# Spacing of the wide weight units in the first phase of an eight-core encoder-layer kernel

**Profile.** How to read it: one execution, slowest core, us unless ns; L and a number is a source line. 1 busy time by engine, 2 the same in 40 slices (tenths; PEclk the granted TensorE clock), 3 DMA queues, 4 the chain that set the end, 5 groups by cost and what they waited for, 6 DMA issues and landing times.

```text
span 973.4 us, 9770 instructions; the slowest of 8 cores (965.6 to 973.4 us)
## 1 busy us (share of the span) xinstructions
PE 794.8 (82%) x3876; PEld 367.0 (38%) x3876; DVE 264.2 (27%) x588; ACT 216.5 (22%) x396; POOL 31.2 (3%) x64
## 2 busy tenths in 40 slices
PE   3899999999999999999978777776767676666665
PEld 1667555566444555555323221222222222121111
DVE  1662552524266333232321121111111111000001
ACT  1541432445232232232100111111111111000000
POOL 1000001112000000001000000000000000000000
PEclk8999999999999999999999999999999999999999
DMA  8999999899999999999999999999999999999993
GB/s 257 324 340 338 337 333 339 269 312 319 325 343 341 339 339 341 335 335 340 339 339 338 315 338 341 339 344 334 343 342 337 340 339 340 333 336 345 340 328 121
DMA packets 47877, 318.15 MB, mean 327 GB/s; under 512 B 5824, under 2 KB 6287, under 8 KB 11480
## 3 DMA queue, kind: packets, MB, share of 16 engines
q1 hardware_dynamic: 46168, 312.12, 95.4%
q0 software_dynamic: 1664, 5.41, 1.7%
HBM read 315.69 MB, written 1.82 MB: 326 GB/s over the span
## 4 chain that ended last, share of the span: by engine, by line
DMA 57%; PE 37%; DVE 2%; SPq 2%; ACT 1%; issue 1%; DVEq 0%; ACTq 0%
DMA w_raw<-in_w_pairs 39%; PE bank L632 36%; DMA w_raw_more<-in_w_pairs 15%; DMA w_raw<-in_w 2%; PE bank L635 1%; SPq L596 1%; DVE w_lo L1181 1%; ACT w_hi L963 1%; SPq L601 0%; SPq L588 0%; DVE mem_row_rms L1243 0%; DVE score L1423 0%; DVE score L1411 0%; DVE top L1421 0%; DVE mem_kT L1271 0%
## 5 line engine op out<-in xcount | busy, mean ns | idle before, releaser
L632 PE MATMUL bank<-w_raw,x_own_gained 128*45 128x512 f32 x660 | 159.0, 609 | 10.4 <-DMA w_raw<-in_w 10.4
L632 PE MATMUL bank<-w_raw,h_gained 128*45 128x512 f32 x480 | 116.8, 607 | 52.3 <-DMA w_raw<-in_w_pairs 50.4
L1181 DVE TENSOR_TENSOR w_lo<-w_raw,w_hi 128x1024 fp32r<-128x1024 f32 (+1 forms) x75 | 88.6, 1187 | 167.2 <-ACT w_hi L963 166.1
L963 ACT CAST w_hi<-w_raw 128x1024 fp32r<-128x1024 f32 (+1 forms) x75 | 75.6, 1014 | 139.0 <-DMA w_raw<-in_w_pairs 102.9
L632 PE MATMUL bank<-w_raw,y_product 128*43 128x512 f32 x272 | 65.3, 600 | 34.4 <-DMA w_raw<-in_w_pairs 34.3
L1330 DVE SCALAR_TENSOR_TENSOR conv<-u,conv_cols,conv 128x43 f32<-128x43 f32 x88 | 17.3, 260 | 224.8 <-ACTq L1062 224.8
L632 PE MATMUL bank<-w_hi,x_hi 128*128 128x512 f32 (+2 forms) x192 | 74.0, 386 | 4.9 <-DVE w_lo L1181 4.7
L632 PEld LDWEIGHTS bank<-w_raw,h_gained 128*45 128x45 f32 x480 | 26.8, 121 | 129.4 <-DMA w_raw<-in_w_pairs 62.4
L632 PEld LDWEIGHTS bank<-w_raw,x_own_gained 128*45 128x45 f32 x660 | 36.4, 121 | 88.7 <-issue 69.0
L632 PE MATMUL bank<-w_hi,x_lo 128*128 128x512 f32 (+2 forms) x192 | 69.4, 361 | 0.0
L632 PE MATMUL bank<-w_lo,x_hi 128*128 128x512 f32 (+2 forms) x188 | 68.0, 362 | 0.0
(11 more groups left out here) (294 smaller groups left out, 842.3 us busy)
## 6 DMA issues: line engine op xcount, KB each, us to landing
w_raw<-in_w_pairs SPq DMA_DIRECT2D x232, 1024.0 KB, 19.6
w_raw_more<-in_w_pairs SPq DMA_DIRECT2D x26, 1024.0 KB, 23.2
w_raw_late<-in_w_pairs SPq DMA_DIRECT2D x22, 1024.0 KB, 18.1
w_raw<-in_w SPq DMA_DIRECT2D x20, 512.0 KB, 14.6
w_raw<-in_w SPq DMA_DIRECT2D x8, 344.0 KB, 9.7
x_raw<-in_xT SPq DMA_DIRECT2D x2, 1024.0 KB, 20.4
mem_raw<-in_memT SPq DMA_DIRECT2D x3, 512.0 KB, 18.8
cache_mem_kT<-in_cache_mem_kT POOLq DMA_DIRECT2D x1, 1024.0 KB, 11.2
```

The source lines that it names most:

```text
L632: return pe.matmul(out, lhsT, rhs, start=first, stop=last)
L963: act.copy(whi[:, n % NH, 0:FLOATS[u]], raw_of(u)).then_inc(s.w_hi, 1)
L1181: dve.tensor_tensor(lo_of(u), raw_of(u), f32(whi[:, n % NH, 0:FLOATS[u]]), ALU.subtract).then_inc(s.w_lo, 1)
```

**Timings so far.**

- time, median of 3 runs: 974.36 us (973.99 to 974.80)
- profiled execution: 975.15 us, span of its slowest core 973.4 us
- spans of the cores: 965.6 to 973.4 us
- busy share of the span: PE 82%, PEld 38%, DVE 27%, ACT 22%, POOL 3%
- moved by DMA: 318.15 MB, mean 327 GB/s
- chain that ended last: DMA 57%, PE 37%, DVE 2%, SyncE's queue 2%, the rest 2%

**Reference program.**

```python
mkv = rmsnorm(mem_prompt, g_mem[l]) @ w_mem_kv[l]
xn = rmsnorm(x, g_mix)
(mq, mk, mv, mo, mi, mf, aq, ak, av, iq, ik, iw, cq, gt) = split_in(xn @ w_in)
...
proj = jnp.einsum('btnc,ncd->btnd', branches, w_branch)
gates = jax.nn.sigmoid(gt.reshape(B, T, N_BRANCH, D_MODEL))
merged = jnp.sum(gates * proj, axis=2)
h = x + merged @ w_out
...
u = rmsnorm(h, g_ffn) @ w_up
# causal depthwise conv of width 3 over u, then gate and value
y = (jax.nn.silu(gate) * val) @ w_down
```

**Change tried.**

`mixed` no longer releases wide units one at a time and at the end of each own job. It appends two of them together, as soon as the share of own units done has made two due (rounded at 0.75). The totals of each group stay as they are. With the shares above that puts two or three own units between twos in the first group, four in the second, three or four in the third, and six or seven in the last. All else that is derived from the order (places, pairs of loads, banks, the units that steps stand behind) is worked out anew by the same code.

```diff
@@ -110,12 +110,9 @@
         for n in range(j.length):
             order.append(j)
             done += 1
-            due = int(done * share + (0.99 if n == j.length - 1 else 0.25))
-            if n == j.length - 1 and done > 0:
-                due = max(due, taken + 1)
-            while taken < min(due, len(others)):
-                order.append(others[taken])
-                taken += 1
+            if int(done * share + 0.75) >= taken + 2:
+                order += others[taken:taken + 2]
+                taken += 2
     return order + others[taken:]
```

**Predicted.** The prediction took the weight stream (DMA) to bound the kernel, with TensorE setting the pace only at about 120 to 255 us. Saved switches of 3.0 us less some 0.5 us gave 974.4 - 2.5 = 971.9 us, range 967.5 to 977.

**After the run.** Slower: a run takes 1.1% more time than it did.

The changed kernel took 986.15 us (median of 4; three executions at 986.06 to 986.23, one at 1008.59) against 974.17 us before: a ratio of 1.0113, 95% interval 1.0091 to 1.0134. It is slower, by some 1.1%. Ratios leave out executions of a slower kind (one die over 1% longer than the other at a lower clock, or over 1.5% above the fastest of the same kernel), so they can differ by 0.1% from the quotient of the medians given, while medians and counts of executions leave out nothing.

A forecast was written before the change was run, and what follows sets the result against it.

The forecast's parts named there:

- The price of the switches: First two groups on TensorE: 0.19 us per round trip between own and wide units, 16 fewer, 3.0 us saved.
- a stall of 4 us: At 175 to 200 us DMA has nothing to do for a while: share 0.84, about 4.0 us lost.
- The gain itself: Whole kernel: 3.0 us of saved switches, some 0.5 us given back to waiting steps, 2.5 us taken off.
- The sum, 974.4 - 2.5 us: Whole kernel: 974.4 us less 2.5 us gives 971.9 us; chance of faster 0.43.
- the chain of waits: Between about 120 and 255 us it runs through TensorE alone; in most other slices DMA is busy throughout.
- The other side: Up to 255 us, uncovered steps in long own runs put TensorE 3 us further behind: about 977 us; slower 0.25.

**Why the prediction was wrong.**

**The outcome in one line.** The change made the kernel 1.1% slower (986.15 us against 974.17 us) because the first three twos of mem_k units (units 4 to 15) bring the granted TensorE clock of at least one pair of neighbouring cores down, in the profiled executions to 0.81 from 43 or 47 us to about 206 us. (A wide unit, as those of mem_k, is multiplied with all 256 rows in three products; an own unit with the core's 45 rows. A pair is called fallen when both of its cores have a mean granted clock below 0.97.) With those twelve units alone put back, all else of the change kept, it took 966.96 us against 968.94 us of the kernel before (ratio 0.9972) and no pair fell in 4 executions. With those twelve units alone changed in the kernel before, it took 985.52 us (ratio 1.0163) and a pair fell in 6 of 6. The changed kernel on the same chip took 982.69 us (ratio 1.0122), with a fallen pair in 5 of 5.

**The price of the switches: right, where the clock holds.** The prediction said that a round trip between own and wide units costs TensorE 0.19 us, and that halving the switches fills a stall of 4 us before 200 us. On a core that keeps its clock four own and two wide units went from 9.58 to 9.49 us with 0.12 us of another step inside, so 0.21 us were saved, and the DMA share at 175 to 200 us went up to 0.98 to 1.00. Two terms were sized a little too high. The 4 us were read from the slowest core, with a DMA share of 0.84; the eight cores had 0.84 to 0.98. And the kernel before already has some wide units side by side, so its first two groups make 30 round trips and the changed ones 16: 14 fewer and not 16, 2.7 us and not 3.0. The gain itself, 2.5 us by the prediction, shows where no pair fell: with the twelve units put back and all else in twos the time was 2.0 us lower (966.96 against 968.94 us), with twos in the later groups alone 1.5 us (967.58 against 969.05 us).

**The step that failed: durations at a clock taken as given.** The sum, 974.4 - 2.5 us, used times of products read at a granted clock of 1.00 and carried them over into the new order; a change of the clock stood in it at nothing, without a reason, and was no rival either. The order itself moved the clock. At 0.81 the products of a wide unit start every 0.26 us and not 0.23, and four own units take 4.34 us and not 3.57:

```profile
118.14 0.55 PE L629 MATMUL bank<-w_hi,mem_hi 128*128 128x512 f32 x1
118.52 0.43 PE L629 MATMUL bank<-w_hi,mem_lo 128*128 128x512 f32 x1
118.79 0.43 PE L629 MATMUL bank<-w_lo,mem_hi 128*128 128x512 f32 x1
...
124.66 4.41 PE L629 MATMUL bank<-w_raw,x_own_gained 128*45 128x512 f32 x16
129.00 0.55 PE L629 MATMUL bank<-w_hi,mem_hi 128*128 128x512 f32 x1
```

This round of two wide and four own units on core 3 of the changed kernel, with no other step in it, takes 129.00 - 118.14 = 10.86 us, where the same round takes 9.49 - 0.12 = 9.37 us on the core at 1.00, and the load of six units takes 6 x 0.524 MB / 339 GB/s = 9.28 us. TensorE, just level with DMA before, is now the slower of the two through the whole mem_v stage. Between 125 and 225 us DMA moved 6.3 MB less on the slowest core than on the fastest of the same execution, 18.6 us at 339 GB/s, and their spans differ by 20.0 us.

**A reading that was too narrow.** The prediction had the chain of waits run through TensorE alone only between 120 and 255 us. In the kernel before it also runs through TensorE from 41 to 59 us and from 66 to 100 us, in the mem_k products, which is where the clock falls in the changed kernel.

**How it shows.** The two cores below belong to one execution of the changed kernel and run the same program (busy PE, PEld, DVE, ACT, POOL; clock; DMA share; GB/s). Core 3, then core 5:

```profile
175.00:200.00 25.00, 24.60 (x104) 13.98 (x102) 7.31 (x10) 5.89 (x11) 3.91 (x7) 0.81 0.81 234
```
```profile
175.00:200.00 25.00, 24.40 (x136) 14.89 (x136) 13.31 (x20) 13.62 (x20) 8.65 (x12) 1.00 1.00 318
```

Busy time is equal, 24.60 and 24.40 us; what was done in it is not, 104 matmul records against 136. A busy share says nothing of this; the clock column does.

**The other side named the wrong cause.** The prediction's way to a slower kernel was exposed steps in long runs of own units, with 977 us. Up to 480 us TensorE waited 7.5 us in all for low parts of the weights on core 3 of the changed kernel and 12.9 us on core 5 (4.6 us on core 5 of the kernel before), and core 5 is the one that ended first, at 964.3 us. Wide units dealt singly without the one at each job's end took 968.32 us (ratio 0.9994), and twos in the three later groups alone 967.58 us (ratio 0.9973, interval 0.9943 to 1.0002). Neither run shows a price for such waits.

**Why 1.1% and not the mean of the cores.** The metric is the slowest core. The changed kernel had a fallen pair in 9 of 9 executions (4 and 5, in two sets of runs) but only 19 of 36 pairs fell; the kernel before had one in 7 of 45 executions on the three chips of the experiments. A fall on one pair of four is enough to set the time: in the changed kernel, and in the one with the twelve units alone changed, a pair with a mean clock of 0.94 to 0.97, as in all profiled falls, ended some 9 to 24 us behind the other cores of its execution. The kernel before was not free of it: its executions with a fallen pair took 981 us and more. Seven executions, two of them of the changed kernel and two of the kernel before, ended at 1008 to 1023 us with pairs at a mean clock of 0.80 to 0.92. None of these was profiled, so that they are the same fall is not shown; without them the changed kernel still has a fallen pair in 7 of 7 and the kernel before in 5 of 43.

**The level and its reach.** The clock of the fallen cores was 0.81, and it fell on pairs: the pair 2 and 3 in one profile, 0 and 1 with 4 and 5 in another, 0 and 1 with 6 and 7 in the third, while the other pair of the same die stood at a mean of 0.98 to 0.99. The page TensorE: Matmul & The Clock Gate of the Trainium skill (Part 1: The HAM clock gate) describes a peak-current limiter that takes the clock of a whole die to 13/16, 81.2%, once three of its cores run dense matmuls. The level agrees with the 0.81 of these traces. The reach does not, and the measurement decides. That the limit is one of current is the page's statement; no run here shows it.

**What stays open.** In units 4 to 15 the first and second two without the third gave 968.0 us and a fallen pair in 3 of 10 executions, the third alone 966.87 us and 1 of 11, against 2 of 19 of the kernel before on that chip; all three together gave 6 of 6 on another chip. Which property of these twelve units counts was not settled. Idle time in front of them is not enough. At 32 to 36 us TensorE was busy for 0.14 to 2.20 of 4.00 us in the three profiles with a fall, over all cores, and for 2.34 to 4.00 us in the kernel before, with the twelve units put back and with the third two alone; but it was busy for only 0.54 to 1.41 us with the first and second two, and for 0.16 to 1.94 us in the execution with twos in the first group alone that kept its clock, and no pair fell in these two profiles. Why one pair of cores falls in an execution and another doesn't stays open too.

**What to carry to other kernels.**

When a reordering puts TensorE's work closer together, read the granted clock per core and stretch before you read anything else, and count the executions in which it falls, since the slowest core decides. A kernel whose TensorE is just level with DMA has no room for a clock of 0.81. Try the new order without its first few units: here twos everywhere but in units 4 to 15 was the one order whose whole interval lay below the kernel before (0.9954 to 0.999, from 4 executions). Price a change in order by rows, but name as a rival that the clock behind those rows moves.

**What the runs showed of the hardware that was not expected.**

- There is a level of the granted clock between 1.2 and 2.4 GHz: 0.81, steady from 48 to 204 us on all ten fallen cores of three profiles. It came on a pair of neighbouring cores at a time (both of the pair in each profile), on one pair or on several.
- Before it fell TensorE had waited for the memory tiles, and had then been busy almost without a gap. The changed kernel, core 3, stretches of 4 us (columns as above), shows the idle time (2.52 busy of 4.00 us, clock 0.51), the busy stretch behind it with the clock back at 1.00, and the fall:

```profile
34.00:38.00 4.00, 2.52 (x12) 2.56 (x13) 3.74 (x10) 3.40 (x6) 0.00 (x0) 0.51 1.05 329
38.00:42.00 4.00, 4.00 (x24) 4.00 (x24) 2.26 (x5) 1.06 (x1) 0.00 (x0) 0.63 1.00 322
42.00:46.00 4.00, 4.00 (x28) 2.32 (x26) 2.62 (x4) 3.70 (x7) 0.00 (x0) 1.00 0.99 327
46.00:50.00 4.00, 4.00 (x31) 3.52 (x28) 2.77 (x6) 1.42 (x2) 0.00 (x0) 0.86 0.99 330
50.00:54.00 4.00, 4.00 (x30) 3.52 (x29) 2.81 (x5) 3.92 (x6) 0.00 (x0) 0.81 1.02 352
```

- In each of the three profiles with falls the clock came back at 205 to 207 us, also on the two cores that had fallen at 43 us and not at 47, while TensorE was busy without a gap. What it did had changed before: on each of the ten fallen cores the last wide product of mem_v started at 194 to 200 us, and from there to the first product of ak, at 204.7 to 206.7 us, came own units, with at most one small step among them. Core 3 of the changed kernel (start, length):

```profile
195.82 0.43 PE L629 MATMUL bank<-w_lo,mem_hi 128*128 128x512 f32 x1
...
198.92 7.37 PE L629 MATMUL bank<-w_raw,x_own_gained 128*45 128x512 f32 x28
206.22 0.42 PE L629 MATMUL bank<-w_hi,x_hi 128*128 128x344 f32 x1
```

No run moved the end of mem_v, so that this brings the clock back is not shown.
